# A hybrid decoder layer on eight cores: a third place for incoming tokens, constant rows written later, final norms pipelined

**Trace summary.** One profiled execution on the slowest core, in us unless ns is written; L12 is line 12 of the kernel. 1 busy time (PEld: TensorE's weight loads), 2 busy tenths in 40 slices (PEclk: granted clock), 3 DMA queues, 4 the chain that ended last, 5 costly groups with the idle time before them and its releaser, 6 DMA issues.

```text
span 4248.8 us, 62923 instructions; the slowest of 8 cores (4214.2 to 4248.8 us)
## 1 busy us (share of the span) xinstructions
PE 3648.2 (86%) x22704; PEld 2065.9 (49%) x22900; DVE 1863.0 (44%) x2643; ACT 1496.4 (35%) x2154; POOL 473.0 (11%) x444
## 2 busy tenths in 40 slices
PE   3577999997888888878999999999895999999990
PEld 1233488653333333333446666654353566664440
DVE  2222210112777777774556666630125665651023
ACT  2233200003777777763444333320112333331000
POOL 3000000001122221122220000000002100000012
PEclk9788999998999999989999999999997999999995
DMA  9633433334111111016354454445546544336555
GB/s 165 148 100 99 95 79 77 76 68 128 53 53 53 53 53 49 16 26 169 129 139 85 76 85 79 77 80 89 115 114 183 124 75 85 73 68 110 93 137 175
DMA packets 173131, 398.66 MB, mean 94 GB/s; under 512 B 61832, under 2 KB 114120, under 8 KB 144024
## 3 DMA queue, kind: packets, MB, share of 16 engines
q0 software_dynamic: 46352, 176.88, 25.0%
q1 hardware_dynamic: 126480, 217.75, 16.6%
HBM read 488.82 MB, written 94.55 MB: 137 GB/s over the span
## 4 chain that ended last, share of the span: by engine, by line
PE 62%; DMA 12%; DVE 10%; ACT 4%; issue 4%; DVEq 3%; POOL 2%; SPq 2%; ACTq 1%; POOLq 0%
PE bank L754 27%; PE bank L774 12%; PE bank L569 5%; PE bank L576 5%; DMA xs<-xx 5%; DVE Rt L1081 4%; DMA x1l<-x_d 3%; PE bank L725 3%; PE bank L624 3%; DVE Pt L1119 2%; PE bank L564 2%; ACT Pt L859 2%; DMA y_d<-ev 2%; POOL yl L1379 1%; DMA yl<-y_d 1%
## 5 line engine op out<-in xcount | busy, mean ns | idle before, releaser
L754 PE MATMUL bank<-on,Wu 128*128 128x344 bf16 x8448 | 1249.6, 311 | 67.4 <-DVE yt L1213 67.4
L754 PEld LDWEIGHTS bank<-on,Wu 128*128 128x128 bf16 x8448 | 824.9, 98 | 491.0 <-issue 70.5
L774 PE MATMUL bank<-Wd,aT 128*128 128x512 bf16 x2758 | 613.4, 382 | 27.7 <-DVE ev L1230 24.7
L859 ACT ACTIVATE Pt<-bank 128x1024 bf16<-128x1024 f32 (+3 forms) x640 | 585.1, 958 | 121.6 <-PE bank L624 91.3
L938 ACT ACTIVATE yt<-bank,cbT_s,cwT_s 128x342 f32<-128x342 f32 x528 | 332.9, 636 | 706.4 <-PE bank L754 695.8
L1210 DVE SCALAR_TENSOR_TENSOR yt<-bank,cwT_s,yt 128x342 f32<-128x342 f32 x528 | 302.6, 573 | 372.4 <-ACT yt L938 372.4
L774 PEld LDWEIGHTS bank<-Wd,aT 128*128 128x128 bf16 x2816 | 277.0, 99 | 363.8 <-issue 38.1
L624 PE MATMUL bank<-qs,Kb 128*128 128x512 bf16 (+3 forms) x1256 | 386.2, 386 | 58.5 <-ACT Pt L859 28.6
L1213 DVE SCALAR_TENSOR_TENSOR yt<-bank,cwT_s,yt 128x342 f32<-128x342 f32 x528 | 303.2, 574 | 40.8 <-issue 1.7
L1230 DVE COPY ev<-bank 128x512 f32<-128x512 f32 x64 | 43.4, 690 | 541.3 <-PE bank L774 474.7
L950 ACT ACTIVATE junk<-ev 128x512 bf16<-128x512 f32 x64 | 40.3, 630 | 626.6 <-DVE ev L1230 622.9
(11 more groups left out here) (179 smaller groups left out, 3380.4 us busy)
## 6 DMA issues: line engine op xcount, KB each, us to landing
Wu<-w_up POOLq DMA_DIRECT2D x88, 1024.0 KB, 8.5
Wd<-w_down POOLq DMA_DIRECT2D x88, 512.0 KB, 6.1
xs<-xx SPq DMA_DIRECT2D x32, 1024.0 KB, 5.8
W<-w_in POOLq DMA_DIRECT2D x16, 1024.0 KB, 10.0
Kb<-k_d SPq DMA_DIRECT2D x32, 512.0 KB, 6.0
xm<-xx SPq DMA_DIRECT2D x16, 1024.0 KB, 6.9
x_d<-mix SPq DMA_DIRECT2D x16, 1024.0 KB, 5.1
y_d<-ev SPq DMA_DIRECT2D x64, 256.0 KB, 5.8
```

The source lines that it names most:

```text
L754: x = e.matmul(B[:, 0:344], lhsT=Wu[u % 3][:, c, part, :], rhs=on2[ps][:, c, g * 342:g * 342 + 344], start=(c == 0), stop=(c == 15))
L774: x = e.matmul(bank[:, tb, :], lhsT=aT[:, fc, c0:c0 + 128], rhs=Wd[wd_slot(p)][:, k, :], start=(fc == 0), stop=(fc == NFC - 1))
L859: e.activation(out=Pt[n % 4][:, :, c0:512], in_=S[:, :, c0:512], func=AF.Exp).then_inc(act_e, 1)
```

**Timings so far.**

| what | value |
|---|---|
| timed runs before | 4301.87 and 4561.1 us, median 4431.48 us |
| time of the profiled execution | 4250.38 us |
| its span, slowest of 8 cores | 4248.8 us (4214.2 to 4248.8 us) |
| PE (TensorE matmul) busy | 3648.2 us (86%) |
| DVE (VectorE) busy | 1863.0 us (44%) |
| ACT (ScalarE) busy | 1496.4 us (35%) |
| chain that ended last | PE 62%, DMA 12%, DVE 10% |

**Task.**

```python
def reference(x, pre_mix_g, w_in, ...):          # x: (4, 4096, 2048) float32
        h = rmsnorm(x, pre_mix_g[l])
        proj = h @ w_in[l]                       # 2048 -> 4368 columns
        ...                                      # o_a: window attention with sinks and ALiBi
        ...                                      # o_b: forgetting attention, c = cumsum(log_f)
        mix = jnp.concatenate([o_a, o_b], axis=-1) @ w_out[l]
        x = x + rmsnorm(mix, post_mix_g[l])
        h = rmsnorm(x, pre_ffn_g[l])
        u = causal_dwconv(h @ w_up[l], conv_w[l], conv_b[l])     # 2048 -> 2 * 5632
        gate, val = jnp.split(u, 2, axis=-1)
        y = (jax.nn.gelu(gate, approximate=True) * val) @ w_down[l]
        x = x + rmsnorm(y, post_ffn_g[l])
```

**Change tried.** Stage 0: a third place `xs2` for incoming tokens, laid over `W2`; loads are issued two blocks earlier; the opening barrier and its waits for constants are gone; each of the eight token tiles has four key jobs instead of six, and the other sixteen come after all tiles; the copies of the constant rows are issued one group per four value jobs instead of at the start. Last stage: the final norm is split into a load (`fl`), the norm (`fin`) and a store (`fs`), which stand at different places of the program; those of the first pass come every sixth up group instead of every second; the scaling and the add are cut into halves of 1024 columns, one added by GpSimd and one by VectorE; the last quarter of the second pass is evicted straight into `yl` and not sent through `y_d`; `ev` has five and six places instead of three, a second `x1l` exists, and the first pass has seven places for down weights instead of eight.

```diff
         hTx = p.tile("hTx", [128, 16, 2048], BF16)
+
+        WX = p.at + 2 * 8192
         W_p = [p.tile(f"W{i}", [128, 16, 256], BF16) for i in range(3)]
         Wc = p.tile("Wc", [128, 16, 272], BF16)
         NORM0 = p.at
-        xs_p = [p.tile(f"xs{i}", [128, D], F32) for i in range(2)]
+        xs_p = [p.tile(f"xs{i}", [128, D], F32) for i in range(2)] + [at("xs2", [128, D], F32, WX)]
...
-        ev = [at(f"ev{i}", [128, 512], F32, X0 + 40960 + 2048 * i) for i in range(3)]
+        ev = [[at(f"ev{i}", [128, 512], F32, X0 + 40960 + 2048 * i) for i in range(3)]
+              + [at(f"ev{i}", [128, 512], F32, X0 + 22528 + 2048 * i) for i in (3, 4)]]
         junk = at("junk", [128, 512], BF16, X0 + 40960 + 6144)
...
-        x1l = p.tile("x1l", [128, D], F32)
+        x1l = [p.tile("x1l0", [128, D], F32)]
+        p = Place(C1 + 32896, X0)
+        x1l.append(p.tile("x1l1", [128, D], F32))
+        ev.append([p.tile(f"ew{i}", [128, 512], F32) for i in range(6)])
...
-            todo = [("f", t), ("ka", t), ("va", t)] + [("k", m, t) for m in range(6)]
+            todo = [("f", t), ("ka", t), ("va", t)] + [("k", m, t) for m in range(4)]
             for i, j in enumerate(todo):
                 add_job(*j)
-                if t < 7 and i in (1, 3, 5, 7):
+                if t < 7 and i in (0, 2, 4, 6):
                     prog_p.append(("tr", 4 * (t + 1) + i // 2))
         prog_p.append(("hb",))
-        for i, (m, t) in enumerate((m, t) for m in (6, 7) for t in range(8)):
+        for i, (m, t) in enumerate((m, t) for m in (4, 5, 6, 7) for t in range(8)):
...
-                    if ps == 1 and n < 16 and n % 2 == 1:
-                        prog_f.append(("fin", 0, n // 2))
+
+                    for kind, n0 in (("fs", 8), ("fl", 1), ("fin", 5)):
+                        if ps == 1 and n >= n0 and (n - n0) % 6 == 0 and (n - n0) // 6 < 8:
+                            prog_f.append((kind, 0, (n - n0) // 6))
...
                 if ps == 1 and nt == 3:
+                    prog_f += [("fl", 1, 0), ("fl", 1, 1)]
                     for tb in range(8):
                         emit(("dl", tb))
-                        if tb >= 1:
-                            prog_f.append(("fin", 1, tb - 1))
-                    prog_f.append(("fin", 1, 7))
+                        prog_f += [("fin", 1, tb), ("fs", 1, tb)]
+                        if tb + 2 < 8:
+                            prog_f.append(("fl", 1, tb + 2))
...
-            return p % 8 if p < 44 else (p - 44) % 11
+            return p % 7 if p < 44 else (p - 44) % 11
...
+        def ev_ring(ps):
+            return 5 if ps == 0 else 6
+
+        def x1_place(k):
+            return 0 if k < 8 else k % 2
+
+        def x1_count(k):
+            return len([q for q in range(k + 1) if x1_place(q) == x1_place(k)])
+
+        def ev_count(ps, tb, nt):
+
+            k = nt * 8 + tb
+            return k // ev_ring(ps) + 1
...
         def tensor(e):
+            e.wait_ge(constc_in, 64)
+            pe_p(e)
             end_stage(e, 0)
-            pe_p(e)
+            pe_a(e)
             end_stage(e, 1)
-            pe_a(e)
-            end_stage(e, 2)
             pe_f_stage(e)
...
+                        q = nt * 8 + tb
+                        ring = ev_ring(ps)
+                        if a[0] == "dl":
+                            if tb >= 2:
+                                e.wait_ge(out_st[tb % 2], 32 * (4 + tb // 2))
+                            else:
+                                e.wait_ge(out_st[tb % 2], 32 * 4)
+                            dst = yl[tb % 2][:, 1536:2048]
                         else:
-                            e.drain()
-                        e.tensor_copy(out=ev[k % 3][:], in_=bank[:, f_bank[key], :]).then_inc(dve_dn, 1)
+                            if q >= ring:
+                                e.wait_ge(act_sq, k - ring + 1)
+                                e.wait_ge(ev_st[ps][q % ring], 16 * (q // ring))
+                            else:
+                                e.drain()
+                            dst = ev[ps][q % ring][:]
+                        e.tensor_copy(out=dst, in_=bank[:, f_bank[key], :]).then_inc(dve_dn, 1)
...
-                    e.scalar_tensor_tensor(out=yl[k % 2][:], in0=yl[k % 2][:], scalar=st3[:, 18 + k % 2:19 + k % 2], in1=gpost2[:],
-                                           op0=ALU.mult, op1=ALU.mult).then_inc(dve_fin, 1)
+                    y = yl[k % 2]
+                    for c0 in (0, 1024):
+                        x = e.scalar_tensor_tensor(out=y[:, c0:c0 + 1024], in0=y[:, c0:c0 + 1024],
+                                                   scalar=st3[:, 18 + k % 2:19 + k % 2], in1=gpost2[:, c0:c0 + 1024],
+                                                   op0=ALU.mult, op1=ALU.mult)
+                        if c0 == 0:
+                            x.then_inc(dve_fin, 1)
+                    e.wait_ge(x1l_in[x1_place(k)], 16 * x1_count(k))
+                    e.drain()
+                    e.tensor_tensor(out=y[:, 1024:2048], in0=y[:, 1024:2048], in1=x1l[x1_place(k)][:, 1024:2048],
+                                    op=ALU.add).then_inc(dve_fin, 1)
...
-            e.dma_start(out=Wc[:], in_=wc_d).then_inc(wc_in, 16)
-            for w in range(3):
+            for w in range(2):
                 load(w)
             n_fill = 0
-            for m in range(8):
-                for hd in range(2):
-                    for a, b in ((64, 67), (70, 128)):
-                        e.dma_start(out=k_d[m, :, a:b, hd, :], in_=kaug_d[a - 64:b - 64].rearrange("r t c -> t r c")
-                                    ).then_inc(fill_st, 16)
-                    e.dma_start(out=q_d[m, 67:128, hd, :], in_=qaug_d[3:64, :]).then_inc(fill_st, 16)
-                    n_fill += 3
+            n_val = 0
             for a in prog_p:
-                if a[0] == "hb":
+                if a == ("tr", 31):
+
+                    e.wait_ge(dve_n, 30)
+                    load(2)
+                elif a[0] == "hb":
                     e.wait_ge(dve_n, NB_P)
                     e.wait_ge(pe_tr, 2 * NB_P)
                     e.memset(zc[:], 0.0)
                     e.drain().then_inc(pool_z, 1)
                 elif a[0] == "job":
                     w = w_index(jobs[a[1]])
+                    if jobs[a[1]][0] == "v":
+
+                        if n_val % 4 == 0:
+                            m, hd = n_val // 8, n_val // 4 % 2
+                            e.wait_ge(pe_mm, a[1])
+                            for r0, r1_ in ((64, 67), (70, 128)):
+                                e.dma_start(out=k_d[m, :, r0:r1_, hd, :], in_=kaug_d[r0 - 64:r1_ - 64].rearrange(
+                                    "r t c -> t r c")).then_inc(fill_st, 16)
+                            e.dma_start(out=q_d[m, 67:128, hd, :], in_=qaug_d[3:64, :]).then_inc(fill_st, 16)
+                            n_fill += 3
+                        n_val += 1
...
-                    ring = 8 if ps == 0 else 11
+                    ring = 7 if ps == 0 else 11
...
-                        piece_done(e, 37)
+                        piece_done(e, 40)
                         load_up(45)
-                        piece_done(e, 39)
+                        piece_done(e, 41)
+                        e.wait_ge(act_sq, 32)
+                        for q in (3, 4):
+                            e.wait_ge(ev_st[0][q], 16 * len([k for k in range(32) if k % 5 == q]))
...
+                    e.wait_ge(dve_fin, 2 * k + 1)
+                    e.wait_ge(x1l_in[x1_place(k)], 16 * x1_count(k))
+                    y = yl[k % 2][:, 0:1024]
+                    e.tensor_tensor(out=y, in0=y, in1=x1l[x1_place(k)][:, 0:1024], op=ALU.add).then_inc(pool_fin, 1)
...
         def gpsimd(e):
-            for dst, src in ((identb, ident_d), (tri, tri_d), (selm, selm_d), (selh, selh_d)):
+            e.dma_start(out=identb[:], in_=ident_d[:, :]).then_inc(constc_in, 16)
+            e.dma_start(out=Wc[:], in_=wc_d).then_inc(wc_in, 16)
+            for dst, src in ((tri, tri_d), (selm, selm_d), (selh, selh_d)):
                 e.dma_start(out=dst[:], in_=src[:, :]).then_inc(constc_in, 16)
             e.memset(onesb[:], 1.0)
             for v in vst:
                 e.memset(v[:], 1.0)
-            e.wait_ge(constc_in, 64)
+            e.drain().then_inc(pool_v, 1)
+            pool_p_stage(e)
...
         def sync_p_stage(e):
             def load_x(b):
-                e.dma_start(out=xs_p[b % 2][:], in_=xx[b * 128:(b + 1) * 128, :]).then_inc(x_in[b % 2], 16)
+                e.dma_start(out=xs_p[b % 3][:], in_=xx[b * 128:(b + 1) * 128, :]).then_inc(x_in[b % 3], 16)
             n_c = 0
             load_x(0)
+            e.dma_start(out=gpre[:], in_=g_pre.broadcast_to([128, D])).then_inc(g_in, 16)
             load_x(1)
+            load_x(2)
+            for dst, src in ((ggT[:], ggT_d[:, :]), (esink[:], sinkT_d[:, :]), (negb[:], b_forget[:, :]),
```

(97 more changed lines are left out.)

29 lines of the change are left out of this document (9 added, 20 removed).

**Effect.** New time over old: 0.925, so faster.

The change made the kernel faster: the ratio to the kernel before is 0.925 (95% interval 0.9218 to 0.9282), and the kernel now takes 3927 to 3933 us. The profiled execution took 3927.25 us (span 3925.7 us) against 4250.38 us.

The account below looks back on a forecast made before the run. TensorE (86% busy) bounds the kernel, so only idle stretches can be won: 4250 - 100 + 10 - 55 - 15 - 75 = 4015 us as profiled; 4050 us said for timed runs, range 3960 to 4200, faster by over 2% at 0.93.

Parts of the forecast that it names:

- The step that failed: Opening projection stage: each token load is issued only when its place is free, so blocks follow about 13 us apart.
- The start: First 460 us, 188 us idle: three places, earlier loads, fewer K jobs bring blocks near 9 us; about 100 us gained.
- The constant rows: Opening stage: fills of constant rows fight token loads for the same DMA engines (share 0.56); moved beside the value jobs.
- The charge for value jobs: Value jobs in the projection stage: fills now running beside them delay value stores, costing 10 us.
- The feared stall of 100 us: Not-faster case: fills' small packets stall value stores 100 us, final norms stay held; ends near 4240 us (within 2%: 0.05).
- Second up pass: Its first blocks: TensorE's 61.6 us wait for VectorE vanishes with norms every six groups and loads ahead; 55 us gained.
- Down passes: Both down passes: waits for `ev` evictions, 27.7 us, shrink with five and six places; 15 us gained.
- Tail: After the last matmul, nearly 96 us: last quarter in SBUF, two norms in flight leave about 20 us; 75 us gained.

**Why the prediction was right, and where it was too small.**

The direction held, and so did where the time was to be won: less idle time on TensorE at the start, in the second up pass, in the down passes and behind the last matmul, and nothing elsewhere (attention and output projection differ by 0.4 us). A profiled execution was forecast at 4015 us and measured 3927 us, with the ratio of the whole at 0.925; 235 us were expected and 323 came. The range given for a timed run, 3960 to 4200 us around 4050, was laid 35 us above the sum because the first timed runs lay higher; the 3927 to 3933 us measured lie below its lower end.

**Main cause.** Half of the gain, 158 us, is at the start, and 140 us of that come from issuing each load of tokens earlier. Before, the load of token block b+2 stood on SyncE's queue behind stores, the stores behind evictions, and the evictions on ScalarE and VectorE behind the norm that waited for the load: a closed loop of 14.0 us in the stretch looked at. Issuing the load one block earlier, with nothing else changed in the old kernel, gave 4096 to 4111 us (ratio 0.9685) and ended the projection at 858.8 us instead of 999.1. Putting two places and the old order back into the changed kernel gave 4063.9 us and 984.2 us. With two places, the load one block earlier and all other parts of the change, the projection ended at 859.3 us; the third place and its second block of lead gave the last 18 us, to 841.5.

**The step that failed: what held the load back, and the size of the start.** The prediction had the load issued "only when the place is free" and counted on the third place. The place was free: in the turn looked at, for 15.5 us before the load was issued. What held the load back was its position on SyncE's queue, and with two places and the earlier issue the kernel took 3932 to 3940 us.

The start was put at 100 us, from blocks about 13 us apart before and near 9 us after, less 10 us for the late constant rows. The first matmul of the first tile's forget-gate job and the last one of the eighth tile's lay at 65.1 and 473.3 us before, 45.2 and 246.7 us after: 14.6 and 7.2 us per block over 28 blocks. In measured terms the sum is 28 × 7.4 = 207 us, plus 20 us for the earlier first job, less 48 us for the fourteen key jobs that moved behind this stretch (3.4 us each), less the 14 us that value jobs now wait: that leaves 165 us, of which 158 came; the missing 7 us fit the lower granted clock around these waits (0.96 from 400 to 600 us). Both paces were thus put too cautiously, and the moved key jobs were named but not priced: the prediction's own paces give 28 × 4 = 112 us, and 64 us once these jobs are taken off. So it is in part luck that 100 came no further from the truth. How the 9 was worked out is not on record. After the change TensorE's granted clock rose from 0.86 to 1.00 once the gaps had closed, and a matmul of the forget-gate job took 379 ns instead of a median of 584 to 590; 7.2 us of work at a granted clock of 0.86 would be an estimated 8.4 us.

**The constant rows.** The prediction named their fight for the DMA engines as part of the start. With all of them put back at the start and the loads ahead, the stage ended only 12 us later and the kernel took 3933 to 3937 us. The charge for value jobs beside them was 10 us: TensorE waits 13.6 us for their evictions, some 21 us with the 7 us put down to the lower clock. The feared stall of 100 us did not come.

**Second up pass.** Forecast 55 us, measured 75.6 us. Before, TensorE waited 61.6 us for VectorE, which stood 48.0 us in final norms waiting for their loads; both waits are gone. The term took the waits alone; the slower matmuls around the gaps, at granted clock 0.82 there, came back as well. Norms six groups apart with their loads ahead were forecast to do it. Moving the loads to stand right before their norms in the program left the pass at 616.6 us, because SyncE still issued them 21 us ahead; which of spacing, lead and the halved norm is needed stays open.

**Down passes.** Forecast 15 us, measured 26.4 us (19.0 and 7.4): of 27.7 us of waits 5.6 are left, and the rest is matmuls that had run slower around the waits (up to 634 ns before, at most 379 after).

**Tail.** Forecast 75 us, measured 63.6 us: 33 us stay behind the last matmul and not 20. The chain of waits of the last 209 us shows why (share by line, then three of its five stores of about 10 us: start, duration, what):

```profile
by line: PE bank L798 44.3%; DMA out<-yl 25.7%; DMA x1l<-x_d 6.9%; DMA y_d<-ew 3.7%; DMA yl<-y_d 2.8%; SPq L1651 2.3%; issue 1.8%; POOL yl L1440 1.6%; DVE yl L1298 1.5%; DVE yl L1291 1.1%; SPq L1646 1.0%; SPq L1624 1.0%; DVE ew L1273 1.0%; 
3859.28 10.04 DMA out<-yl
3872.22 9.79 DMA out<-yl
3897.01 9.83 DMA out<-yl
```

The pace of a block is now the landing of its store, about 10 us, plus what SyncE does between: it waits for each store before it issues the next load, and the next store stands behind that load in its program. The stores follow 12.3 us apart, the forecast had 11, and TensorE's blocks 10.7 us: the norms fall behind by a little with each block. With one norm in flight instead of two, 62.6 us stayed behind the last matmul.

One thing in the tail was overlooked. The last quarter was to go no longer through `y_d`, but only its eviction and the loads were changed. SyncE still stores a tile of `ew` to `y_d` for each of the eight blocks, 256 KB that nothing reads, between the loads and the next store to `out`:

```profile
3869.49 0.33 SPq L1645 DMA_DIRECT2D yl<-y_d  x1
3870.40 0.37 SPq L1624 DMA_DIRECT2D y_d<-ew  x1
3870.87 1.26 SPq L1651 DMA_DIRECT2D out<-yl  x1
```

It takes some 0.4 us of SyncE's time per block and adds traffic where the DMA engines are at 0.72 (the last 31 us); what leaving it out would bring was not run.

**What to carry to other kernels.**

Look for closed loops that run through the queue that issues DMAs: a load stands behind stores, the stores behind evictions and the evictions behind work that waits for the load, so all engines idle for a part of each turn. Here issuing the load one block earlier, an edit of a few lines, was worth 140 us, and a third buffer with one more block of lead another 18 us of the stage. Before adding a buffer, ask whether the existing one is filled as soon as it is free; here it lay free for 15.5 us, longer than a whole turn of the loop. Moving bulk copies out of a start-up paid little once loads were ahead of their use, and three times as much where they were not (12 and 37 us here, what the copies cost in their new place taken off). Work moved out of a loop that is bound by something else is not saved but added behind it: fourteen key jobs cost 48 us there. And when a result no longer goes through memory, look whether its store has gone too.

**What the runs showed of the hardware that was not expected.**

The add at the end of a norm was cut into halves for GpSimd and VectorE, but the two do not run side by side. The timeline of the changed kernel, for one norm in the pass and for the last one:

```profile
3033.72 3.19 POOL L1440 TENSOR_TENSOR yl<-yl,x1l 128x1024 f32<-128x1024 f32 x1 [5.49 <-DVE yl L1291]
3034.77 3.22 DVE L1298 TENSOR_TENSOR yl<-yl,x1l 128x1024 f32<-128x1024 f32 x1
3915.48 2.34 POOL L1440 TENSOR_TENSOR yl<-yl,x1l 128x1024 f32<-128x1024 f32 x1 [9.31 <-DMA x1l<-x_d]
3915.69 3.21 DVE L1298 TENSOR_TENSOR yl<-yl,x1l 128x1024 f32<-128x1024 f32 x1
```

VectorE's half takes 1.22 us at its shortest and 3.2 us when GpSimd's has begun just before; 2.34 us less the 0.21 us between the starts, plus about 1.2 us, is close to the 3.21 us seen, which fits a later one that waits for the earlier one. GpSimd's 3.19 us in the first pair fit it too: it began while VectorE's second scaling ran, until 3034.70, and 0.98 us of waiting plus 2.34 us is close to 3.19. The whole add on GpSimd took 4.50 us before, so the halving saved about 1.1 us per block and not half. The Trainium skill, page "SBUF — State Buffer", section "🔬 SBUF: two separate sides", has a port pair that whichever of VectorE, with two inputs in SBUF as here, and GpSimd starts first holds for its whole instruction, and this trace agrees.
